# Expert loads ahead of the router, and one loop over the expert tiles on each engine

## The edit

- The loads of expert 3 (gate, down, up) are issued between the row stores of the output projection, the down weights of expert 1 in one piece, and the gate of expert 2 after the last row store; expert 2's up and down wait for the first gather. Router weights and router scratch move to other SBUF columns, and the normed rows use three buffers in place of four.
- The transposes of a row for the router are placed between the two products of an output tile, the router's product behind the tile; the last `route` call but one takes rows 2 and 3, the last row 4 alone.
- Each token has the number of its slot (place plus 64 times the expert's first tile) for both its experts. GpSimd subtracts 64 per tile and works out which of the two falls into the tile, instead of keeping a table by expert.
- ScalarE, VectorE and GpSimd have one loop over all tiles. The first gather stands ahead of GpSimd's loop, and iteration w gathers tile w + 1.
- The row numbers of the results stand in one column of `y_all` per tile instead of being shifted through three tiles.

```diff
+        y_all = sb("y_all", [P, TILES_MAX + 4], U32)
...
-        hf = [reg_x[:, D * (i % 4):D * (i % 4) + D] for i in range(NT)]
+        hf = [band[:, 4096 + D * (i % 3):4096 + D * (i % 3) + D] for i in range(NT)]
...
@@ -372,40 +371,38 @@
             sp.wait_ge(s["op_out"], 4)
             load_gate(0, 0)
             sp.wait_ge(s["glu_ps"], GB)
-            sp.dma_start(down_m[1][:, 0:2048], down_v[1][:, 0:2048]).then_inc(s["down_part"], 16)
+            load_down(1, 1)
             sp.wait_ge(s["op_ps"], NT)
+            sp.wait_ge(s["weighed"], GB)
+            sp.wait_ge(s["states_out"], 32)
+            sp.wait_ge(s["cache_out"], 16 * 2 * (NB + 2))
             load_up(1, 1)
+            early = [lambda: load_gate(3, 3), lambda: load_down(3, 3), lambda: load_up(3, 3)]
             for i in range(NT - 1):
                 sp.wait_ge(s["op_out"], NT + i + 1)
                 sp.dma_start(rows_of(resid_scr)[:, i], resid[:, i, :]).then_inc(s["resid_kept"], 16)
                 sp.wait_ge(s["ffn_done"], i + 1)
                 sp.dma_start(hf_rows[i], hf[i]).then_inc(s["hf_kept"], 16)
-
+                if i < 3:
+                    early[i]()
             sp.wait_ge(s["op_ps"], 2 * NT)
             load_gate(1, 1)
-            load_gate(2, 2)
             sp.wait_ge(s["op_out"], 2 * NT)
             sp.dma_start(rows_of(resid_scr)[:, NT - 1], resid[:, NT - 1, :]).then_inc(s["resid_kept"], 16)
             sp.wait_ge(s["ffn_done"], NT)
             sp.dma_start(hf_rows[NT - 1], hf[NT - 1]).then_inc(s["hf_kept"], 16)
-            sp.dma_start(down_m[1][:, 2048:4096], down_v[1][:, 2048:4096]).then_inc(down_in[1], 16)
+            sp.wait_ge(s["hf_kept"], 16 * NT)
+            load_gate(2, 2)
             sp.wait_ge(s["ffn_sq"], NT)
             sp.wait_ge(s["resid_kept"], 16 * NT)
             sp.wait_ge(s["xf_tr"], NT)
+            sp.wait_ge(s["row_in"], 16)
             load_up(2, 2)
             load_down(2, 2)
-            sp.wait_ge(s["hf_kept"], 16 * NT)
-            load_gate(3, 3)
-
             sp.wait_ge(s["pos_done"], 1)
-
-            sp.wait_ge(s["states_out"], 32)
-            sp.wait_ge(s["cache_out"], 16 * 2 * (NB + 2))
-            load_up(3, 3)
-            load_down(3, 3)
...
@@ -547,60 +541,49 @@
                 pool.indirect_dma_start(y_scr2, bass.IndirectOffsetOnAxis(y_now[:], 0), y_out, None,
                                         bounds_check=4 * TOK + P - 1, oob_is_err=False).then_inc(s["y_kept"], 16)
-            pool.wait_ge(s["ffn_sq"], NT)
             put_rows()
             pool.wait_ge(s["hf_kept"], 16 * NT)
+            pool.wait_ge(s["idx_ready"], 1)
+            gather()
             pool.wait_ge(s["pos_done"], 1)
-            pool.sem_inc(s["base_step"], 1)
-            with pool.Fori(0, NE) as e:
-                first, end = tiles_of(pool, e)
-                pool.wait_ge(s["base_step"], e + first + 1)
-                pool.tensor_copy(place_b, place_e[:, bass.ds(e, 1)].rearrange("p e c i -> p (e c) i"))\
-                    .then_inc(s["base_step"], 1)
-                with pool.Fori(first, end) as w:
-                    pool.wait_ge(s["base_step"], e + w + 2)
-                    pool.wait_ge(s["sel_ready"], w + 1)
-                    pool.tensor_tensor(place_c, place_b, zero_nt[:], ALU.add).then_inc(s["place_ready"], 1)
-                    pool.wait_ge(s["place_ready"], w + 1)
-                    pool.tensor_tensor(place_b, place_b, tile_tt[:], ALU.subtract).then_inc(s["base_step"], 1)
-                    pool.wait_ge(s["idx_ready"], w + 1)
-                    pool.wait_ge(s["xt_ready"], w + 1)
-                    gather()
-                    pool.wait_ge(s["y_kept"], 16 * w + 16)
-                    pool.sem_inc(s["row_asked"], 1)
-                    pool.tensor_copy(y_now[:], y_next[:]).then_inc(s["y_moved"], 1)
-                    pool.wait_ge(s["y_moved"], 2 * w + 1)
-                    pool.sem_inc(s["row_asked"], 1)
-                    pool.tensor_copy(y_next[:], y_mid[:]).then_inc(s["y_moved"], 1)
-                    pool.wait_ge(s["y_moved"], 2 * w + 2)
-                    pool.sem_inc(s["row_asked"], 1)
-                    pool.tensor_copy(y_mid[:], y_new[:]).then_inc(s["y_shift"], 1)
-                    pool.wait_ge(s["y_copied"], w + 2)
-                    pool.wait_ge(s["y_shift"], w + 1)
-                    put_rows()
-
-            pool.sem_inc(s["place_ready"], 2)
             tiles = pool.value_load(first_i[0:1, NE:NE + 1], min_val=1, max_val=TILES_MAX)
-            pool.wait_ge(s["idx_ready"], tiles + 1)
-            pool.wait_ge(s["xt_ready"], tiles + 1)
-            gather()
-            pool.sem_inc(s["y_shift"], 1)
-            pool.wait_ge(s["y_kept"], 16 * tiles + 16)
-            pool.sem_inc(s["row_asked"], 1)
-            pool.tensor_copy(y_now[:], y_next[:]).then_inc(s["y_moved"], 1)
-            pool.wait_ge(s["y_moved"], 2 * tiles + 1)
-            pool.sem_inc(s["row_asked"], 1)
-            pool.tensor_copy(y_next[:], y_mid[:]).then_inc(s["y_moved"], 1)
-            pool.wait_ge(s["y_moved"], 2 * tiles + 2)
-            pool.sem_inc(s["row_asked"], 1)
-            pool.wait_ge(s["y_copied"], tiles + 2)
-            put_rows()
-            pool.wait_ge(s["y_kept"], 16 * tiles + 32)
-            pool.sem_inc(s["row_asked"], 1)
-            pool.tensor_copy(y_now[:], y_next[:]).then_inc(s["y_moved"], 1)
-            pool.wait_ge(s["y_moved"], 2 * tiles + 3)
-            pool.wait_ge(s["y_copied"], tiles + 3)
-            put_rows()
+            with pool.Fori(0, tiles) as w:
+                pool.wait_ge(s["sel_ready"], w + 3)
+                pool.sem_inc(s["row_asked"], 1)
+                pool.tensor_scalar(slot_of, slot_of, -float(TT), None, ALU.add).then_inc(s["slot_step"], 1)
+                pool.wait_ge(s["slot_step"], 5 * w + 1)
+                pool.sem_inc(s["row_asked"], 1)
+                pool.tensor_scalar(step_of[:, 0], slot_of[:, 1], 0.0, None, ALU.is_ge)
+                pool.tensor_scalar(step_of[:, 1], slot_of[:, 1], float(TT), None, ALU.is_lt).then_inc(s["slot_step"], 1)
+                pool.wait_ge(s["slot_step"], 5 * w + 2)
+                pool.sem_inc(s["row_asked"], 1)
+                pool.tensor_tensor(place_c[:, 1], step_of[:, 0], step_of[:, 1], ALU.mult)
+                pool.tensor_tensor(next_of[:, 0], slot_of[:, 1], slot_of[:, 0], ALU.subtract).then_inc(s["slot_step"], 1)
+                pool.wait_ge(s["slot_step"], 5 * w + 3)
+                pool.sem_inc(s["row_asked"], 1)
+                pool.tensor_tensor(next_of[:, 1], next_of[:, 0], place_c[:, 1], ALU.mult).then_inc(s["slot_step"], 1)
+                pool.wait_ge(s["slot_step"], 5 * w + 4)
+                pool.sem_inc(s["row_asked"], 1)
+                pool.tensor_tensor(place_c[:, 0], next_of[:, 1], slot_of[:, 0], ALU.add).then_inc(s["slot_step"], 1)
+                pool.wait_ge(s["slot_step"], 5 * w + 5)
+                pool.sem_inc(s["place_ready"], 1)
+                pool.wait_ge(s["idx_ready"], w + 2)
+                pool.wait_ge(s["xt_ready"], w + 2)
+                gather()
+                pool.wait_ge(s["y_kept"], 16 * w + 16)
+                pool.sem_inc(s["row_asked"], 1)
+                pool.tensor_copy(y_now[:], y_all[:, bass.ds(w, 1)]).then_inc(s["y_moved"], 1)
+                pool.wait_ge(s["y_moved"], w + 1)
+                pool.wait_ge(s["y_copied"], w + 2)
+                put_rows()
+
+            for n in range(2):
+                pool.wait_ge(s["y_kept"], 16 * tiles + (16 + 16 * n))
+                pool.sem_inc(s["row_asked"], 1)
+                pool.tensor_copy(y_now[:], y_all[:, bass.ds(tiles + n, 1)]).then_inc(s["y_moved"], 1)
+                pool.wait_ge(s["y_moved"], tiles + (1 + n))
+                pool.wait_ge(s["y_copied"], tiles + (2 + n))
+                put_rows()
             pool.wait_ge(s["y_kept"], 16 * tiles + 48)
             pool.sem_inc(s["rows_done"], 1)
@@ -931,7 +914,7 @@
                 xf = probs[:, i % 2].rearrange("p (k t) -> p k t", k=KD)
                 if i == 0:
                     pe.wait_ge(s["w_r_done"], 1)
-                elif i == 3:
+                elif i == NT - 1:
                     pe.wait_ge(s["lg_read"], 1)
                 to = logits(i)
                 for k in range(KD):
@@ -945,8 +928,8 @@
                 if i == 0:
                     pe.wait_ge(s["weighed"], GB)
                 out_project(t, 0)
-                if i >= 2:
-                    router(i - 2)
+                if i >= 1:
+                    router_turn(i - 1)
                 out_project(t, 1)
                 if t == 4:
@@ -957,9 +940,8 @@
                                         ones[:, 0:1], start=True, stop=True)
                     ins.then_inc(s["ssq_ps"], 1)
                 if i >= 1:
-                    router_turn(i - 1)
+                    router(i - 1)
             router_turn(NT - 1)
-            router(NT - 2)
             router(NT - 1)
@@ -988,13 +970,13 @@
```

(183 more changed lines are left out.)

6 lines of the change are left out of this document (removed).

## What the kernel has to compute

```python
def _hier_moe(x, w_rg, b_rg, w_re, b_re, w_g, w_u, w_d):
    lg = x @ w_rg + b_rg
    pg = softmax(lg)
    _, gsel = top_k(lg, 1)
    le = (x @ w_re + b_re).reshape(t, 4, 8)
    le_g = einsum('tge,tg->te', le, one_hot(gsel))
    tv, ti = top_k(le_g, 2)
    w = softmax(tv) * sum(pg * one_hot(gsel))
    eid = gsel * 8 + ti
    gates = sum(one_hot(eid, 32) * w)
    for e in range(32):
        h = silu(x @ w_g[e]) * (x @ w_u[e])
        y += gates[:, e] * (h @ w_d[e])

x = x + concat(rmsnorm(attn), rmsnorm(ssm)) @ w_out
x = x + _hier_moe(rmsnorm(x), ...)
y = rmsnorm(x, g_final)
```

## Baseline

| quantity | before |
|---|---|
| time, median of 3 runs | 846.84 us |
| profiled execution, its own time | 848.45 us |
| its span | 846.4 us |
| PE busy | 747.2 us, 88% |
| PE weight loads busy | 478.1 us, 56% |
| DVE / ACT / POOL busy | 320.7 / 213.2 / 166.8 us |
| DMA moved | 255.38 MB, mean 302 GB/s |
| chain that ended last | PE 75%, DMA 10%, DVE 9%, ACT 3%, issue 2% |

### One profiled run, no edit

One profiled execution on the slowest core, in us unless ns is written; L12 is line 12 of the kernel. 1 busy time (PEld: TensorE's weight loads), 2 busy tenths in 40 slices (PEclk: granted clock), 3 DMA queues, 4 the chain that ended last, 5 costly groups with the idle time before them and its releaser, 6 DMA issues.

```text
span 846.4 us, 15194 instructions
## 1 busy us (share of the span) xinstructions
PE 747.2 (88%) x5062; PEld 478.1 (56%) x5063; DVE 320.7 (38%) x777; ACT 213.2 (25%) x448; POOL 166.8 (20%) x380
## 2 busy tenths in 40 slices
PE   4999974799999981999999969879999999999964
PEld 2555553557554561666666646446666666666631
DVE  4888769690235363222212211112222222222216
ACT  3201234411522230122222221122222222222213
POOL 2024010500002002322232221221322232223210
PEclk9999988999989985999999999999999999999997
DMA  8403062075736359999999999999999988999926
GB/s 304 152 0 116 32 79 56 2 166 158 263 108 272 126 222 395 426 426 427 426 426 427 426 429 428 427 427 427 426 427 430 427 361 357 429 425 427 396 104 286
DMA packets 47609, 255.38 MB, mean 302 GB/s; under 512 B 19642, under 2 KB 24634, under 8 KB 34112
## 3 DMA queue, kind: packets, MB, share of 16 engines
q1 hardware_dynamic: 40576, 242.86, 72.1%
q0 software_dynamic: 6240, 11.46, 3.5%
q10 hardware_dynamic: 768, 0.72, 0.2%
HBM read 241.38 MB, written 22.30 MB: 312 GB/s over the span
## 4 chain that ended last, share of the span: by engine, by line
PE 75%; DMA 10%; DVE 9%; ACT 3%; issue 2%; another core or an unknown queue 1%; POOLq 0%; SPq 0%; POOL 0%; DVEq 0%; ACTq 0%
PE pair L1013 24%; PE pair L1037 14%; PE pair L773 8%; PE pair L624 7%; DMA slot<-in_w_exp_up 6%; PE pair L1014 4%; PE pair L988 2%; PE pair L625 2%; PE pair L1026 2%; PE pair L912 1%; DMA hf_scr<-band 1%; DMA band<-in_x_t 1%; PE pair L669 1%; PE pair L688 1%
## 5 line engine op out<-in xcount | busy, mean ns | idle before, releaser
L1013 PE MATMUL pair<-slot,probs 128*64 128x256 f32 x576 | 133.4, 392 | 12.7 <-DMA slot<-in_w_exp_up 11.6
L1013 PE MATMUL pair<-band,probs 128*64 128x256 f32 x608 | 135.8, 382 | 4.8 <-DMA ext<-in_w_exp_up 3.7
L1014 PE MATMUL pair<-slot,probs 128*64 128x256 f32 x576 | 133.5, 392 | 0.0
L1715 DVE TENSOR_TENSOR ext<-iota_t,ext 128x640 bf16<-128x640 f32 x38 | 32.0, 842 | 261.2 <-POOL ext L563 255.1
L1013 PEld LDWEIGHTS pair<-slot,probs 128*64 128x64 f32 x576 | 81.3, 142 | 50.8 <-issue 27.6
L1013 PEld LDWEIGHTS pair<-band,probs 128*64 128x64 f32 x608 | 83.9, 138 | 40.9 <-issue 16.1
L624 PE MATMUL pair<-band,slot 128*128 128x512 f32 x160 | 84.1, 608 | 13.3 <-DMA slot<-in_w_in_qkv 11.0
L539 POOL DMA_INDIRECT probs<-hf_scr,row_u x38 | 40.1, 1056 | 216.7 <-DVE row_u L1727 205.5
L1014 PEld LDWEIGHTS pair<-slot,probs 128*64 128x64 f32 x576 | 81.4, 142 | 0.0
L1014 PE MATMUL pair<-band,probs 128*64 128x256 f32 x352 | 77.8, 380 | 0.0
L773 PE MATMUL pair<-slot,band 128*128 128x512 f32 x160 | 74.8, 609 | 0.9 <-DVE band L1560 0.9
(11 more groups left out here) (370 smaller groups left out, 1040.4 us busy)
## 6 DMA issues: line engine op xcount, KB each, us to landing
slot<-in_w_exp_up SPq DMA_DIRECT2D x16, 2048.0 KB, 30.2
slot<-in_w_exp_gate SPq DMA_DIRECT2D x16, 2048.0 KB, 25.6
band<-in_w_exp_gate SPq DMA_DIRECT2D x16, 2048.0 KB, 26.5
slot<-in_w_exp_down SPq DMA_DIRECT2D x15, 2048.0 KB, 31.9
band<-in_w_exp_up SPq DMA_DIRECT2D x8, 2048.0 KB, 29.2
band<-in_w_exp_down SPq DMA_DIRECT2D x8, 2048.0 KB, 29.8
ext<-in_w_exp_up SPq DMA_DIRECT2D x8, 2048.0 KB, 32.8
ext<-in_w_exp_down SPq DMA_DIRECT2D x8, 2048.0 KB, 33.8
```

The source lines that it names most:

```text
L1013: pe.matmul(gu[j][0:TT], lhs, gate_w[e_n][:, h, c, out], start=n == 0, stop=n == KD - 1)
L1014: ins = pe.matmul(gu[j][TT:P], lhs, up_w[e_n][:, h, c, out], start=n == 0, stop=n == KD - 1)
L1715: tt(sel, iota_t[:].unsqueeze(1).to_broadcast([P, NT, P]), place_of[:, 0].unsqueeze(2).to_broadcast([P, NT, P]), ALU.is_equal)
```

## On the chip

The kernel now needs 11.3% more time.

The changed kernel takes 943.16 us (median of 4 runs, 940.23 to 944.45) against 846.41 us for the kernel before (median of 4 runs): ratio 1.113, 95% interval 1.1081 to 1.1179. It is 97 us slower where 8.5 us less was forecast. The profiled execution has a span of 938.3 us (before 846.4), TensorE busy for 781.9 us (before 747.2), and TensorE's share of the chain that ended last is 38% where it was 75%; 27% of that chain now is one transfer, the indirect store of result rows.

The account below looks back on a forecast made before the run. The prediction took the end to be set by the seam between output projection and experts, and behind it by the weight stream. It summed 846.8 - 8.5 to about 838 us, between 832 and 844.

Parts of the forecast that it names:

- GpSimd's longer chain per tile and the lost loop overheads: Tile loop of the expert stage: both were claimed to lie off the path, with no term in the sum.
- the sum: Whole kernel: 846.8 us less 8.5 us from an earlier first expert matmul, about 838 us.
- The seam: Between output projection and experts: gather starts some 4 us earlier, takes about 3.5 us; first expert matmul 8.5 us earlier.
- The stream: Weight loads behind the seam: 7 MB moved ahead put them about 10 us ahead; TensorE's weight waits stay about the same.
- The slower way that was named: Last two norms each wait 4.9 us for a row store, seam gains nothing: about 857 us; chance of slower 0.06.

## Review

### Why the prediction was wrong

**The step that failed** is the sentence that GpSimd's longer chain per tile and the lost loop overheads lie off the path: the sum put them at nothing. It did not ask what each operation in GpSimd's new order waits for. Hoisting the first gather put the gather of the tile two ahead in front of the store of results in each iteration, and so made the store wait for row numbers that are made only behind the SiLU product of the tile at work, while the next SiLU waits for the store. In one lap read while the weights stream, this ring takes 15.9 us (from one store at 509.10 us to the next at 525.00); without it a tile takes about 12.2 us when it waits for no weights. Over all 37 tiles the average rose from 12.9 to 15.6 us. It is the main cause of the loss: with the store of rows put ahead of the gather in each iteration, and nothing else altered, the kernel takes 837.8 us in place of 943.16, against 849.03 for the kernel before on that chip.

**Where the loss shows.** TensorE waited 82.0 us for the SiLU product and was busy 36.0 us longer than in the kernel with the store first (781.9 against 745.9 us). That kernel in turn waits 11.0 us for weights, 2.1 us more for gathers and 5.0 us more for ScalarE's copies, so the two differ by about 82.0 + 36.0 - 18.1 = 99.9 us; their spans differ by 938.3 - 836.6 = 101.7 us. Of the 36.0 us longer busy time 35.2 lie in the down products, which stand right behind that wait (171.8 against 136.6 us for the same 592 matmuls), and it goes with the granted clock. Busy time by stretch of the changed kernel:

```profile
502.00:505.70 3.70, 1.28 (x8) 0.96 (x7) 1.33 (x5) 2.78 (x5) 0.00 (x0) 1.00 0.98 376
505.70:510.90 5.20, 5.12 (x16) 1.94 (x18) 1.32 (x3) 0.27 (x1) 3.24 (x6) 0.67 1.01 419
...
518.00:521.50 3.50, 1.53 (x14) 1.26 (x13) 1.24 (x5) 2.68 (x5) 0.00 (x0) 1.00 0.98 384
521.50:526.60 5.10, 4.99 (x31) 2.65 (x32) 1.41 (x3) 0.28 (x2) 3.06 (x5) 1.00 0.99 414
```

TensorE is busy for 1.28 of 3.70 us, then the clock of the next stretch is 0.67 of 2.4 GHz on average, part of it at 1.2 GHz, and the 16 matmuls of the down product take 5.35 us; in the kernel before they take 3.65. One lap later TensorE is busy for 1.53 of 3.50 us and the clock of the next stretch stays at 1.00: not each such wait costs clock. Over the expert stage the clock is 0.92 (340 to 890 us), and 0.98 with the store first (340 to 795 us). The Trainium skill, page "TensorE: Matmul & The Clock Gate", Part 1, says that the gate that follows TensorE's activity has only the levels 1.2 and 2.4 GHz and falls after idle time; the first of these two laps agrees, and in the second the clock did not fall.

**What is needed for the loss.** The dependence is needed: without it, with the store of rows ahead of the gather, stores that land in 8.2 us (median) cost nothing, and in the kernel before a store issued at 331.48 us took as long (waited for until 340.15). That the slow landing is needed too is argued from the ring, of which it is 8.8 of 15.9 us; no run shows it. With the store first but made to wait for the same row numbers, the kernel took 878.83 us in one run, 41 us more than without that wait. That need not all be the price of the dependence: TensorE's waits there were for gathers (36.1 us, 19 times), which went out behind the store and 1.8 us after it, and how the 41 us divide was not shown. The five new slot operations of 2.2 us per tile are harmless in two places, ahead of the store with the gather last (837.8 us) and at the end of the iteration (838.59 us), and harmful in a third: with the hoist undone and the slot operations ahead of the gather of the same iteration, the kernel took 900.92 us, since selection, slot operations and gather then make a ring of their own of 14.3 us.

**What was right, and hidden.** The forecast of 838 us was for a kernel whose tile loop runs as before, and the kernel with the store first is one, at 837.8 us. That the two numbers meet is in part luck: on the chip of that run the kernel before takes 849.03 us, so the gain is 11.2 us where 8.5 were forecast. The seam: the first expert matmul was forecast at 330.5 us; it came at 332.54 in the changed kernel and at 330.77 with the store first, 339.00 before. Counted from the eviction of the projection's last tile, which came at 308.97, 307.57 and 307.25 us, the seam is 23.6, 23.2 and 31.7 us long. The weights moved ahead of the router fill the stretch from 270 to 307 us (DMA share 0.88 after, 0.31 before) without holding the projection up: TensorE is busy in all of its 37 us in both. The stream: it was forecast that waits for weights would stay about as they were. With the store first they are 11.0 us (7.7 + 3.3), before 16.4 (11.6 + 3.7 + 1.1), and 3.2 us of that gain go to a wait for a gather in the loop. Busy time from 400 to 600 us with the store first:

```profile
400.00:600.00 200.00, 186.15 (x1404) 122.05 (x1401) 41.05 (x105) 47.39 (x91) 62.72 (x151) 0.97 1.01 427
```

TensorE is busy for 186.15 us there, against 181.12 before and 165.62 in the changed kernel. The sum of that kernel against the one before: 8.2 us from the seam, 2.5 from the tile loop (475.25 against 477.75 us), -0.9 from the end, together 9.8 us of span. This is one profile of each; the 2.5 us of the tile loop are less than the spread between runs of one kernel (843.26 to 853.0 us for the kernel before on that chip).

**The slower way that was named**, norms waiting for row stores behind 2 MB loads, did not come about: VectorE shows no wait for a row store there. The way that came about was not among those named.

**What stays open.** Which of the early loads, the router's new order and the shorter path to the first gather gives how much of the 8.2 us at the seam was not tried; nor was a second buffer for the result rows, which would cut the ring at another link.

### What to carry to other kernels

When an operation is moved one iteration ahead in an engine's program, write down for each operation behind it what that now waits for, and follow the chain on until it comes back to the engine that started it; a ring that closes over one iteration sets the rate where its links add up to more than the work of the busiest engine, however idle each engine on it looks. GpSimd was busy for 21% of the span while the order of its program set the pace. Where the prefetch (the gather of a later tile) waits for something late, issue what releases others (the store that frees a buffer) ahead of it. With a gather whose row numbers are a tile older, and the slot operations last, the gather ahead of the store cost nothing (838.59 us).

### What the runs showed that was not expected

An indirect store of 128 rows of 2 KB lands 2.62 us after its issue at the quiet end of the kernel and about 9 us while the weights stream at about 400 GB/s (8.80 and 8.96 us in two laps; with the store issued ahead of the gather and made to wait for the row numbers, the copy that waits for it starts 9.4 us after the issue). The Trainium skill, page "DMA: Bandwidth & Descriptors", section "Queues, rings and completion order", says that each DMA engine goes round the queues that have work, a packet at a time; a store that shares the engines with the stream would then be slowed whatever stands ahead of it in its own queue, and the runs agree in that, but none shows the packets themselves.

The second surprise was how little moves a tile loop from one ring to another. The same GpSimd operations, without a change in their number, gave 837.8 us in the order slot operations, store, gather; 943.16 us in the order slot operations, gather, store; 900.92 us in that same order with each gather made one iteration later; and 838.59 us with each gather one iteration later and the slot operations last.
